# Compressed-block projections of the paged cache: one block-diagonal 128x128 matmul in place of four 64x64 tiles, and loops in place of unrolled rounds

## The chip, the core and the metric

One core of a Trainium2 chip runs one inference step of a hybrid decoder layer. TensorE (PE) multiplies, ScalarE (ACT) applies functions, VectorE (DVE) works element by element, GpSimd (POOL) clears and issues DMAs, SyncE (SP) issues DMAs. The time is device microseconds of one execution; lower is better. Times before: 4036.12, 4039.86 and 4055.54 us, median 4039.86.

## The reference

The layer runs a feed-forward half step, a mixing step and a second half step over 1024 prompt tokens and 8 samples of 8 new tokens. Part of the mixing step of the samples is the compression of their cached keys and values: every block of 64 positions of the paged cache becomes one key and one value per head.

```python
def nsa_compress(kb, w1, b1, w2):
    hid = jax.nn.gelu(jnp.einsum('bnphd,pde->bnhe', kb, w1) + b1)
    return hid @ w2

def nsa_prepare(kv4, cmp_w1, cmp_b1, cmp_w2):
    ...
    ck = nsa_compress(blocks[:, :, :, 0], cmp_w1[0], cmp_b1[0], cmp_w2[0])
    cv = nsa_compress(blocks[:, :, :, 1], cmp_w1[1], cmp_b1[1], cmp_w2[1])
```

The sum runs over the 64 positions p of a block and the 64 components d. `w1` is 2 kinds x 64 p x 64 d x 64 e, `w2` is 2 kinds x 64 x 64. A page holds 128 positions, that is two blocks ("halves"), 2 kinds, 2 heads and 64 d. There are 8 samples of 32 pages; the prompt's own 8 pages are compressed with them.

## The kernel before

Every stage is a block of its own with one instruction stream per engine and semaphores between them; a stage begins when the one ahead has ended on all engines. Here the stages are, in order: feed-forward 1, `project` (z = h @ w_in, line 475), `token_rows`, `gates`, `lambda_scale`, `sign`, `compress` (line 883), then attention and the rest.

`compress` works in three rounds of three samples (the third sample of the last round is the prompt). A round is two chunks c of 48 pages. A page lies in SBUF with its 128 positions on the partitions: positions of the first block on partitions 0 to 63, those of the second on 64 to 127; along a partition lie (kind, head, d). One matmul takes one d: the moving operand is `pages[half, c, :, kind, :, d]`, 48 pages x 2 heads = 96 columns, each 64 fp32 values (256 bytes) from the next; the stationary one is the 64x64 slice of `w1` for this d and kind. For each d there are four such matmuls, one per kind and half (line 938). A half picks the array's rows (input partitions), a kind its columns (output partitions), so each of the four has a 64x64 quarter of the array of its own. The 64 matmuls over d add up in PSUM. An fp32 matmul is recorded in the trace as two weight loads and two matmuls (passes).

When a chunk is multiplied, one gelu of ACT (line 973) reads both PSUM banks of the chunk; when both chunks are, `project_blocks` multiplies by `w2` (lines 950 and 954), and VectorE copies the result to `ckT` and `cv`. SP, ACT and POOL each load a third of a chunk's pages (`load_pages`, 16 DMAs of 128 KB), into the buffer of a chunk as soon as PE has multiplied it. The first chunk's pages are loaded in `gates`. `w1` is loaded in `project`, by SP, between its fifth and sixth round of weights (line 492); `w2` and `b1` at the start of `compress`, by ACT, ahead of ACT's page loads. PE starts after these two.

## Time and profile before

| | |
|---|---|
| times of three runs | 4036.12, 4039.86, 4055.54 us |
| median | 4039.86 us |
| profiled execution's own time | 4055.54 us |
| its span | 4054.0 us |
| mean granted clock of PE | 0.917 |
| `compress`, from PE's first matmul of line 938 to its last of line 954 | 1565.5 to 1739.0 us |

The profile is of the slowest of the three runs. A span runs from the first to the last instruction. PEld is the weight load of PE, recorded apart. A granted clock of 1.00 is 2.4 GHz, 0.50 is 1.2 GHz. A row's form, as `64*64 64x96 f32`, reads: stationary 64 rows by 64 columns, moving 64 partitions by 96 columns. Where several matmuls run together, each has its own record, and a group's busy time counts overlapping records once.

### The profile page before, as it was taken

The numbers are of one execution on the slowest core, as the hardware profiler recorded it, in microseconds if no ns is written. First come the engines' busy times: TensorE is split into PE (matmuls) and PEld (weight loads), VectorE is DVE, ScalarE is ACT, GpSimd is POOL, SyncE is SP. The second block draws the span as 40 slices with busy tenths as digits, with TensorE's granted clock in tenths as the row PEclk, the third lists the DMA queues.
The fourth block names the chain that finished last, engine by engine and source line by source line (L and its number), as shares of the span: only waits on it lengthen the run. The fifth ranks groups of instructions, "written<-read, shape, count | busy, mean of one in ns | idle before, by whom it ended". The sixth has DMA issues, their size and how long they took to land. (4 is left out here: it accounts for less than half of the span.)

```text
span 4054.0 us, 67670 instructions
## 1 busy us (share of the span) xinstructions
PE 3445.4 (85%) x25898; PEld 3109.4 (77%) x25898; DVE 1446.3 (36%) x2761; ACT 1075.6 (27%) x2093; POOL 373.0 (9%) x515
## 2 busy tenths in 40 slices
PE   3999999974999945958888878799777599999994
PEld 3999999964999935846665656556776599999994
DVE  5232333353101010024534446566433432333325
ACT  3211122121111110013433335467322221222111
POOL 2000000001000002123323210000001200000001
PEclk7999999987999977979989888799888799999997
DMA  2111111102523256568878731100350111111111
GB/s 81 42 47 36 41 52 41 47 0 87 134 89 91 81 211 193 158 197 303 306 260 303 278 121 32 43 1 1 110 184 10 47 37 46 41 52 41 46 31 44
DMA packets 293731, 402.09 MB, mean 99 GB/s; under 512 B 50021, under 2 KB 222438, under 8 KB 293462
## 3 DMA queue, kind: packets, MB, share of 16 engines
q1 hardware_dynamic: 255958, 309.58, 23.9%
q0 software_dynamic: 24368, 79.26, 5.5%
q10 hardware_dynamic: 13200, 10.65, 0.9%
q8 instruction: 112, 1.84, 0.2%
q14 instruction: 93, 0.76, 0.1%
HBM read 356.11 MB, written 47.27 MB: 100 GB/s over the span
## 5 line engine op out<-in xcount | busy, mean ns | idle before, releaser
L423 PE MATMUL ps<-f_hh,f_wh 128*128 128x364 f32 x2112 | 696.7, 330 | 81.4 <-DVE f_wl L368 81.4
L423 PE MATMUL ps<-f_hl,f_wh 128*128 128x364 f32 x2112 | 696.4, 330 | 0.0
L423 PE MATMUL ps<-f_hh,f_wl 128*128 128x364 f32 x2112 | 696.1, 330 | 0.0
L423 PEld LDWEIGHTS ps<-f_hh,f_wh 128*128 128x128 f32 x2112 | 398.3, 189 | 83.0 <-issue 83.0
L423 PEld LDWEIGHTS ps<-f_hl,f_wh 128*128 128x128 f32 x2112 | 398.8, 189 | 0.0
L423 PEld LDWEIGHTS ps<-f_hh,f_wl 128*128 128x128 f32 x2112 | 398.7, 189 | 0.0
L569 PE MATMUL ps<-pj_hh,pj_wh 128*128 128x364 f32 (+1 forms) x936 | 309.0, 330 | 52.4 <-DVE pj_wl L554 52.4
L443 PE MATMUL ps<-f_uh,f_wl 128*128 128x364 f32 x1056 | 348.3, 330 | 0.0
L443 PE MATMUL ps<-f_ul,f_wh 128*128 128x364 f32 x1056 | 346.3, 328 | 0.0
L443 PE MATMUL ps<-f_uh,f_wh 128*128 128x364 f32 x1056 | 345.7, 327 | 0.0
L368 DVE TENSOR_TENSOR f_wl<-f_raw,f_wh 128x1024 fp32r<-128x1024 f32 x132 | 157.2, 1220 | 506.6 <-ACT f_wh L342 495.9
L398 DVE TENSOR_TENSOR f_f<-ps,f_f 128x1092 f32<-128x1092 f32 x176 | 228.0, 1296 | 267.7 <-PE ps L443 267.7
L569 PE MATMUL ps<-pj_hl,pj_wh 128*128 128x364 f32 (+1 forms) x936 | 308.7, 330 | 0.0
L569 PE MATMUL ps<-pj_hh,pj_wl 128*128 128x364 f32 (+1 forms) x936 | 308.7, 330 | 0.0
L342 ACT ACTIVATE f_wh<-f_raw 128x1024 fp32r<-128x1024 f32 x132 | 134.7, 1054 | 409.8 <-PE ps L443 409.3
L569 PEld LDWEIGHTS ps<-pj_hh,pj_wh 128*128 128x128 f32 (+1 forms) x936 | 174.7, 187 | 54.4 <-DVE pj_wl L554 52.9
L554 DVE TENSOR_TENSOR pj_wl<-pj_raw,pj_wh 128x1024 fp32r<-128x1024 f32 x39 | 47.8, 1226 | 423.8 <-ACT pj_wh L532 423.8
L443 PEld LDWEIGHTS ps<-f_ul,f_wh 128*128 128x128 f32 x1056 | 198.9, 188 | 0.0
L443 PEld LDWEIGHTS ps<-f_uh,f_wl 128*128 128x128 f32 x1056 | 198.8, 188 | 0.0
L443 PEld LDWEIGHTS ps<-f_uh,f_wh 128*128 128x128 f32 x1056 | 198.3, 188 | 0.0
L938 PE MATMUL ps<-pages,w 64*64 64x96 f32 x3072 | 167.6, 403 | 33.3 <-DMA cp_b<-cmp_b 33.3
L1553 ACT ACTIVATE sa_kT<-ps 128x512 f32<-128x512 f32 x200 | 118.4, 592 | 266.5 <-PE ps L1381 265.9
(357 smaller groups left out, 5305.7 us busy)
## 6 DMA issues: line engine op xcount, KB each, us to landing
dpage<-cache_diff_kv SPq DMA_DIRECT2D x256, 512.0 KB, 7.3
f_raw<-ffn_w SPq DMA_DIRECT2D x132, 512.0 KB, 4.4
npage<-cache_nsa_kv POOLq DMA_DIRECT2D x256, 128.0 KB, 5.8
z_scratch<-pj_z POOLq DMA_DIRECT2D x38, 546.0 KB
pj_raw<-w_in SPq DMA_DIRECT2D x38, 512.0 KB, 4.3
pages<-cache_nsa_kv SPq DMA_DIRECT2D x96, 128.0 KB
pages<-cache_nsa_kv POOLq DMA_DIRECT2D x80, 128.0 KB, 5.7
pages<-cache_nsa_kv ACTq DMA_DIRECT2D x80, 128.0 KB, 6.3
```

Of the source, the lines that this page charges most:

```text
L342: act.activation(wh[:, j % 3, :], raw[:, j % 3, :], ACT.Copy).then_inc(w_high, 1)
L368: dve.tensor_tensor(wl[:, j % 3, :], raw[:, j % 3, :], wh[:, j % 3, :].bitcast(F32), ALU.subtract).then_inc(w_split, 1)
L398: dve.tensor_tensor(acc, G.ps[:, s:s + NCH, 0:CH], acc, ALU.add).then_inc(down_added[o % 2], 1)
L423: last = pe.matmul(G.ps[:, s + c, 0:CH], w[a][:, j % 3, k * P:(k + 1) * P], h[b][:, k, c * CH:(c + 1) * CH], start=(k == 0 and n == 0), st ...
L443: last = pe.matmul(G.ps[:, s + c, 0:CH], w[a][:, (4 + m) % 3, o * P:(o + 1) * P], uu[b][:, m, c * CH:(c + 1) * CH], start=(m == 0 and n == ...
L554: dve.tensor_tensor(wl[:, j, :], raw[:, j, :], wh[:, j, :].bitcast(F32), ALU.subtract).then_inc(w_split[j], 1)
L569: last = pe.matmul(G.ps[0:cols, 3 * j + c, 0:CH], w[a][:, j, k * cols:(k + 1) * cols], h[b][:, k, c * CH:(c + 1) * CH], start=(k == 0 and ...
L938: mm = pe.matmul(G.ps[PART[kind], 2 * c + half, 0:chunk * KVH], w1[PART[half], d, PART[kind]], pages[PART[half], c, :, kind, :, d], start= ...
L1553: key_copies(act, g, n, even[i], k_even, lambda dst, src: act.activation(dst, src, ACT.Copy))
```

## The change

- `w1` grows from [128, 64, 128] to [128, 2, 64, 128]: for each kind and d a 128x128 tile with the 64x64 weights twice, at rows and columns 0 to 63 and at rows and columns 64 to 127. The other two quarters are zero; POOL clears them at the start of `project`, and SP waits for that ahead of its four loads.
- A chunk is 2 kinds x 64 d matmuls of 128x128 by 96 columns. The rows of the array are all 128 positions of a page, the output partitions are (half, e). All of one kind come first, then the other; there are two PSUM banks, one per kind, for both chunks.
- The gelu is split by kind: each reads one bank.
- `w2` is laid out as two zero-padded tiles, `w2k` and `w2v`, which POOL clears at the start of `compress`; ACT waits for that and fills them by 6 DMAs, and `b1` by 2. PE waits for all 8. Page loads wait for the clearing as well. The keys' projection can start with the first kind's gelu; its matmuls are 128x128.
- The three rounds are loops on every engine that had them unrolled; the last round, or the last two, stand apart where they differ.

PE in `compress` before: the rows of the program, with how often each stands in a row. `pages` is the chunk's pages, `w` is `w1`, `cp_w` is `w2`, `cp_hid` the gelu's output.

```order
L938 MATMUL ps<-pages,w 64x96 x512
L950 MATMUL ps<-cp_hid,cp_w 64x96 x4
L954 MATMUL ps<-cp_w,cp_hid 32x64 x12
L938 MATMUL ps<-pages,w 64x96 x512
L950 MATMUL ps<-cp_hid,cp_w 64x96 x4
L954 MATMUL ps<-cp_w,cp_hid 32x64 x12
L938 MATMUL ps<-pages,w 64x96 x512
```

The same place after (`cp_w2k` and `cp_w2v` are the two padded tiles):

```order
L946 REGISTER_ALU
L948 MATMUL ps<-pages,w 128x96 x128
L946 REGISTER_ALU
L948 MATMUL ps<-pages,w 128x96 x128
L955 REGISTER_ALU
L960 MATMUL ps<-cp_hid,cp_w2k 128x96 x4
L965 MATMUL ps<-cp_w2v,cp_hid 32x64 x12
L970 REGISTER_ALU
L970 COMPARE_AND_BRANCH
L948 MATMUL ps<-pages,w 128x96 x256
```

512 matmuls a round become 256, each on the whole array; two rounds are a loop, the third stands behind it.

ACT at the start of `compress`, before:

```order
L964 UNCONDITIONAL_BRANCH
L966 DMA cp_w<-cmp_w 128x64
L967 DMA cp_b<-cmp_b 128x1
L875 UNCONDITIONAL_BRANCH
L875 ISA
L876 TENSOR_LOAD pt
```

and after:

```order
L978 UNCONDITIONAL_BRANCH
L987 DMA cp_w2k<-cmp_w 64x64 x4
L987 DMA cp_w2v<-cmp_w 64x64 x2
L989 DMA cp_b<-cmp_b 64x2x1 x2
L879 UNCONDITIONAL_BRANCH
L879 ISA
L880 TENSOR_LOAD pt
```

Two small DMAs ahead of ACT's page loads (which begin with the load of page numbers from `pt`) become eight.

```diff
             [sem(f"{what}{j}") for j in range(2)] for what in ("raw_in", "w_high", "w_split", "z_ready", "z_copied", "z_out"))
-        x_stored, w1_in = sem("x_stored"), sem("w1_in")
+        x_stored, w1_cleared, w1_in = sem("x_stored"), sem("w1_cleared"), sem("w1_in")
         w, h = (wh, wl), (hh, hl)
...
+                sp.wait_ge(w1_cleared, 2)
                 for kind in range(2):
...
                         part = slice(half * HD, (half + 1) * HD)
-                        sp.dma_start(G.w1[part, :, kind * HD:(kind + 1) * HD], G.cmp_w1[kind]).then_inc(w1_in, 16)
+                        sp.dma_start(G.w1[part, kind, :, part], G.cmp_w1[kind]).then_inc(w1_in, 16)
...
         def _(pool):
+            for half in range(2):
+                pool.memset(G.w1[half * HD:(half + 1) * HD, :, :, (1 - half) * HD:(2 - half) * HD], 0.0).then_inc(w1_cleared, 1)
             with pool.Fori(0, rounds) as g:
...
-        w2, b1 = sb("w2", [P, HD]), sb("b1", [P, 1])
+        w2k, w2v, b1 = sb("w2k", [P, 2, KVH, P]), sb("w2v", [P, 2, HD]), sb("b1", [P, 2])
         pages, page_in = G.pages, G.page_in
...
         sem = sem_maker(nc, ctx, "cp")
-        weights_in = sem("weights_in")
-        multiplied, hid_done = ([sem(f"{what}{c}") for c in range(2)] for what in ("multiplied", "hid_done"))
+        cleared, weights_in = sem("cleared"), sem("weights_in")
+        hid_ready, hid_done = sem("hid_ready"), [sem(f"hid_done{kind}") for kind in range(2)]
+        multiplied = [sem(f"multiplied{c}") for c in range(2)]
         c_ready, c_copied = sem("c_ready"), sem("c_copied")
         block = ctx.enter_context(nc.Block())
-        PART = [slice(h * HD, (h + 1) * HD) for h in range(2)]
         def load(eng, which, g, c, s):
-            if g:
-                eng.wait_ge(multiplied[c], g)
+            eng.wait_ge(cleared, 2)
+            eng.wait_ge(multiplied[c], g)
             load_pages(nc, G, eng, which, g, c, s)
...
         def _(pool):
+            pool.memset(w2k[:], 0.0).then_inc(cleared, 1)
+            pool.memset(w2v[:], 0.0).then_inc(cleared, 1)
             load(pool, mybir.EngineType.Pool, 0, 1, 2)
-            for g in range(1, rounds - 1):
+            with pool.Fori(1, rounds - 1) as g:
                 for c in range(2):
...
             load(sp, mybir.EngineType.SP, 0, 1, 0)
-            for g in range(1, rounds):
+            with sp.Fori(1, rounds) as g:
                 for c in range(2):
...
                     pe.wait_ge(page_in[c][s], g * (16 * share) + (16 * share, 0, 16)[s if last else 0])
-                if g:
-                    pe.wait_ge(hid_done[c], g)
-                for d in range(HD):
-                    for kind in range(2):
-                        for half in range(2):
-                            mm = pe.matmul(G.ps[PART[kind], 2 * c + half, 0:chunk * KVH], w1[PART[half], d, PART[kind]], pages[PART[half], c, :, kind, :, d],
-                                           start=(d == 0), stop=(d == HD - 1))
+                for kind in range(2):
+                    pe.wait_ge(hid_done[kind], g * 2 + c)
+                    for d in range(HD):
+                        mm = pe.matmul(G.ps[:, kind, 0:chunk * KVH], w1[:, kind, d, :], pages[:, c, :, kind, :, d],
+                                       start=(d == 0), stop=(d == HD - 1))
+                        if d == HD - 1 and kind == 0:
+                            mm.then_inc(hid_ready, 1)
                 mm.then_inc(multiplied[c], 1)
             def project_blocks(g):
-                if g:
-                    pe.wait_ge(c_copied, g)
-                for c in range(2):
-                    pe.wait_ge(hid_done[c], g + 1)
+                pe.wait_ge(hid_done[0], g * 2 + 2)
+                pe.wait_ge(c_copied, g)
                 for half in range(2):
-                    keys = G.ps[:, 4, 0:2 * npages].rearrange("d (a b) -> d a b", b=2)[:, :, half]
+                    keys = G.ps[:, 2, 0:2 * npages].rearrange("d (a b) -> d a b", b=2)[:, :, half]
                     for h in range(KVH):
-                        pe.matmul(keys[PART[h]], w2[PART[0], :], hid[PART[0], half, :, h], start=True, stop=True)
+                        pe.matmul(keys, w2k[:, half, h, :], hid[:, 0, :, h], start=(h == 0), stop=(h == KVH - 1))
+                pe.wait_ge(hid_done[1], g * 2 + 2)
                 for s in range(trio):
...
                         for h in range(KVH):
-                            last = pe.matmul(G.ps[half * PAGES:(half + 1) * PAGES, 5, s * P + h * HD:s * P + (h + 1) * HD],
-                                             hid[PART[1], half, s * PAGES:(s + 1) * PAGES, h], w2[PART[1], :], start=True, stop=True)
+                            last = pe.matmul(G.ps[half * PAGES:(half + 1) * PAGES, 3, s * P + h * HD:s * P + (h + 1) * HD],
+                                             hid[:, 1, s * PAGES:(s + 1) * PAGES, h], w2v[:, half, :], start=True, stop=True)
                 last.then_inc(c_ready, 1)
-            pe.wait_ge(weights_in, 16 * 2)
-            for g in range(rounds):
+            pe.wait_ge(weights_in, 16 * 8)
+            with pe.Fori(0, rounds - 1) as g:
                 hidden(g, 0)
-                hidden(g, 1, last=(g == rounds - 1))
+                hidden(g, 1)
                 project_blocks(g)
+            hidden(rounds - 1, 0)
+            hidden(rounds - 1, 1, last=True)
+            project_blocks(rounds - 1)
...
         def _(act):
-            act.dma_start(w2[:], G.cmp_w2.rearrange("k e d -> (k e) d")).then_inc(weights_in, 16)
-            act.dma_start(b1[:], G.cmp_b1).then_inc(weights_in, 16)
+            act.wait_ge(cleared, 2)
+            for kind in range(2):
+                for half in range(2):
+                    part = slice(half * HD, (half + 1) * HD)
+                    for h in range(KVH):
+                        dst = w2k[part, half, h, h * HD:(h + 1) * HD] if kind == 0 else w2v[part, half, :]
+                        if kind == 0 or h == 0:
+                            act.dma_start(dst, G.cmp_w2[kind]).then_inc(weights_in, 16)
+            for half in range(2):
+                act.dma_start(b1[half * HD:(half + 1) * HD, :], G.cmp_b1).then_inc(weights_in, 16)
             def gelu(g, c):
-                act.wait_ge(multiplied[c], g + 1)
-                if g:
+                for kind in range(2):
+                    ready, count = ((hid_ready, g * 2 + c + 1), (multiplied[c], g + 1))[kind]
+                    act.wait_ge(weights_in, 16 * 8)
+                    act.wait_ge(ready, count)
                     act.wait_ge(c_ready, g)
-                act.activation(hid[:, :, c * chunk:(c + 1) * chunk, :], G.ps[:, 2 * c:2 * c + 2, 0:chunk * KVH].rearrange("p b (a h) -> p b a h", h=KVH),
-                               ACT.Gelu_apprx_tanh, bias=b1[:]).then_inc(hid_done[c], 1)
+                    act.activation(hid[:, kind, c * chunk:(c + 1) * chunk, :], G.ps[:, kind, 0:chunk * KVH].rearrange("p (a h) -> p a h", h=KVH),
+                                   ACT.Gelu_apprx_tanh, bias=b1[:, kind:kind + 1]).then_inc(hid_done[kind], 1)
             load(act, mybir.EngineType.Activation, 0, 1, 1)
-            act.wait_ge(weights_in, 16 * 2)
-            for g in range(rounds - 2):
+            with act.Fori(0, rounds - 2) as g:
                 for c in range(2):
...
         def _(dve):
-            for g in range(rounds):
+            with dve.Fori(0, rounds) as g:
                 dve.wait_ge(c_ready, g + 1)
-                dve.tensor_copy(G.ckT[:, g * trio:(g + 1) * trio, :], G.ps[:, 4, 0:2 * npages].rearrange("p (s b) -> p s b", s=trio))
-                dve.tensor_copy(G.cv[:, g * trio:(g + 1) * trio, :], G.ps[0:2 * PAGES, 5, 0:trio * P].rearrange("p (s b) -> p s b", s=trio)
+                dve.tensor_copy(G.ckT[:, bass.ds(g * trio, trio), :], G.ps[:, 2, 0:2 * npages].rearrange("p (s b) -> p s b", s=trio))
+                dve.tensor_copy(G.cv[:, bass.ds(g * trio, trio), :], G.ps[0:2 * PAGES, 3, 0:trio * P].rearrange("p (s b) -> p s b", s=trio)
                                 ).then_inc(c_copied, 1)
...
     G.w_in, G.w_out, G.w_up_nsa, G.w_up_diff = a["w_in"], a["w_out"], a["w_up_nsa"], a["w_up_diff"]
-    G.cmp_w1, G.cmp_w2, G.cmp_b1 = a["cmp_w1"], a["cmp_w2"], a["cmp_b1"].rearrange("k (e o) -> (k e) o", o=1)
+    G.cmp_w1, G.cmp_w2, G.cmp_b1 = a["cmp_w1"], a["cmp_w2"], a["cmp_b1"].rearrange("k e -> e k")
     G.cache_nsa, G.cache_diff, G.win, G.page_table = a["cache_nsa_kv"], a["cache_diff_kv"], a["state_win_kv"], a["page_table"]
...
-            G.w1 = shelf.enter_context(nc.sbuf_tensor("w1", [P, HD, 2 * HD], F32, side="right"))
+            G.w1 = shelf.enter_context(nc.sbuf_tensor("w1", [P, 2, HD, 2 * HD], F32, side="right"))
             project(nc, G)
...
```

## Rows read from the trace of the kernel before

**Rows 1.** The page, part 1: busy us (share of the span) and instructions of each engine.
```profile
PE 3445.4 (85%) x25898; PEld 3109.4 (77%) x25898; DVE 1446.3 (36%) x2761; ACT 1075.6 (27%) x2093; POOL 373.0 (9%) x515
```

**Rows 2.** Waits, 1530 to 1750 us: who waited <- for whom: us, times, longest.
```profile
ACT cp_hid L973 <- PE ps L938: 139.9, 5, 29.5
...
PE ps L938 <- DMA cp_b<-cmp_b: 33.3, 1, 33.3
...
PE ps L950 <- ACT cp_hid L973: 1.9, 3, 0.6
```

**Rows 3.** Timeline of PE, 1560 to 1741 us: start us, length us, instructions, [idle before].
```profile
1565.53 55.93 PE L938 MATMUL ps<-pages,w 64*64 64x96 f32 x1024 [33.32 <-DMA cp_b<-cmp_b]
1622.10 0.56 PE L950 MATMUL ps<-cp_hid,cp_w 64*64 64x96 f32 x8 [0.64 <-ACT cp_hid L973]
1622.58 0.89 PE L954 MATMUL ps<-cp_w,cp_hid 64*32 64x64 f32 x24
```

**Rows 4.** Three stretches, line 938: length, PE and PEld busy, clock, DMA share, GB/s.
```profile
1566.00:1570.00 4.00, 4.00 (x80) 4.00 (x78) 0.50 0.67 169
1575.00:1585.00 10.00, 10.00 (x192) 8.98 (x188) 1.00 1.08 349
1700.00:1710.00 10.00, 10.00 (x192) 8.23 (x186) 1.00 0.01 2
```

**Rows 5.** Groups by form, line 938 and 950 from 1571 us: busy us, mean ns | idle.
```profile
L938 PE MATMUL ps<-pages,w 64*64 64x96 f32 x2976 | 162.3, 403 | 0.0
...
L950 PE MATMUL ps<-cp_hid,cp_w 64*64 64x96 f32 x24 | 1.7, 253 | 1.9 <-ACT cp_hid L973 1.9
...
L973 ACT ACTIVATE cp_hid<-ps,cp_b 128x192 f32<-128x192 f32 x6 | 2.6, 426 | 139.9 <-PE ps L938 139.9
```

**Rows 6.** Timeline of PE, 2163 to 2165.5 us.
```profile
2164.21 1.06 PE L1444 MATMUL ps<-dpage,sa_pdT 128*32 128x128 f32 x32
```

**Rows 7.** Timeline of PE, 1960 to 1962 and 2546 to 2549 us.
```profile
1960.47 1.75 PE L1470 MATMUL ps<-sa_join_n,sa_on 128*128 128x64 f32 x14
...
2546.66 1.50 PE L770 MATMUL ps<-pd_v,pd_aT 128*128 128x128 f32 x12
```

**Rows 8.** Timeline of ACT's DMA issues, 1562 to 1582 us, and the page, part 6.
```profile
1563.02 0.35 ACTq L966 DMA_DIRECT2D cp_w<-cmp_w  x1
1563.40 0.46 ACTq L967 DMA_DIRECT2D cp_b<-cmp_b  x1
...
1566.65 15.09 ACTq L879 DMA_DIRECT2D pages<-cache_nsa_kv  x16
...
pages<-cache_nsa_kv ACTq DMA_DIRECT2D x80, 128.0 KB, 6.3
```

**Rows 9.** Groups by form, POOL's memsets.
```profile
L332 POOL MEMSET f_f<- 128x8736 f32 x2 | 14.8, 7377 | 1.5 <-POOLq L55 1.5
...
L1055 POOL MEMSET ss_q<- 128x512 f32 x1 | 0.5, 524 | 68.9 <-POOLq L55 68.9
...
L1319 POOL MEMSET sa_qn<- 128x128 f32 x1 | 0.2, 204 | 0.0
```

**Rows 10.** Timeline of PE, 2571 to 2574 us, and the stretch with its clock (0.50).
```profile
2571.30 2.96 PE L1841 MATMUL ps<-ckT,pn_q 64*128 64x16 f32 x26 [14.14 <-DMA pn_q<-z_scratch]
...
2571.50:2574.00 2.50, 2.50 (x26) 2.50 (x26) 0.00 (x0) 0.00 (x0) 0.00 (x0) 0.50 1.07 361
```

**Rows 11.** Timeline of SP, PE and POOL, 950 to 992 us.
```profile
955.90 8.06 SPq L489 DMA_DIRECT2D x_scratch<-xT_before  x8
964.72 28.39 SPq L500 DMA_DIRECT2D pj_raw<-w_in  x5
...
974.24 0.67 PE L569 MATMUL ps<-pj_hh,pj_wh 128*128 128x364 f32 x1 [52.37 <-DVE pj_wl L554]
...
991.16 0.73 POOL L521 DMA_DIRECT2D z_scratch<-pj_z  x1 [36.51 <-ACT pj_z L537]
```

**Rows 12.** The page, part 5: line 423, busy us, mean ns | idle before, releaser.
```profile
L423 PE MATMUL ps<-f_hh,f_wh 128*128 128x364 f32 x2112 | 696.7, 330 | 81.4 <-DVE f_wl L368 81.4
```

## The prediction

> **What bounds the kernel now.** The page first: TensorE (PE) is busy 85% of the span of 4054.0 us [rows 1], so what lengthens a stretch of PE work lengthens the run, unless PE was waiting in it. The change touches two stages, the projection into z (lines 475 to 574) and `compress`. The waits of the stretch 1530 to 1750 us [rows 2] say who leads in `compress`: ScalarE (ACT) waits 139.9 us for PE, PE waits once for a DMA (33.3 us, ahead of the stage's first matmul) and otherwise 1.9 us in all for ACT. The page loads never hold it up. So the stage is as long as its PE stream.
>
> PE's order in time [rows 3] shows the first of three like rounds: 1024 recorded matmuls of line 938 in 55.9 us, and 2.0 us more to the end of the projection. An fp32 matmul is recorded as two passes, so 1024 records are two chunks of 256 matmuls. Without the last pass's tail of 0.4 us a chunk takes (55.93 - 0.40) / 2 = 27.77 us. There are 64 d, two passes and four 64x64 tiles: 128 sets of four passes that run together, 217 ns a set. The rows by stretch [rows 4] show how firm this is: 192 records in 10 us (184 starts, 54 ns each, 217 a set) with 349 GB/s of DMA beside them and with 2 GB/s, and 80 records in 4 us at a granted clock of 0.50, the same pace. A pace that neither the 1.2 nor the 2.4 GHz level nor the DMA alters is not that of the array.
>
> **What would set it.** Three rows for comparison. Line 950 has the same form, 64*64 with 96 columns, and is recorded at 253 ns where line 938 has 403 [rows 5]; its operand lies 8 bytes apart, that of line 938 256 bytes (`pages[.., d]` with 64 d of 4 bytes). Four tiles at once are not dear in themselves: line 1444 runs four 128*32 tiles over 128 adjacent columns, 32 records in 1.06 us, (1.06 - 0.27) / 7 = 113 ns a set [rows 6]. So I put the 217 down to the read of the moving operand in large strides.
>
> The Trainium skill says the same ("SBUF — State Buffer", Door 1: The DMA port swizzle): reads that stay in a 16-byte line run at full rate, and each step to a new line is penalised. The factor of 403 to 253 agrees with it in kind.
>
> **The change, part by part.** The block-diagonal weights make one 128*128 matmul out of the two halves, so a chunk has 64 d times 2 kinds times 2 passes = 256 passes one after the other instead of 128 sets. The pass period p decides: a chunk is 256 p, break-even with 27.77 us at p = 108 ns.
>
> - p from below: line 1470 (128*128, 64 adjacent columns) does 14 records in 1.75 us, (1.75 - 0.28) / 13 = 113 ns each, and line 770 (128 columns) 12 in 1.50 us, (1.50 - 0.28) / 11 = 111 [rows 7]. Half the columns, the same pace: the load of a 128-column fp32 weight sets it. I write 111.
> - p from above: 217, if one strided pass over 128 partitions costs what a set costs now.
> - What I take: in a set each partition is read by two streams and the weight loads are 64 columns wide, about 111 / 2 = 55 ns. I read 217 as 160 for the read (1.67 ns a column) plus one load that a slow read does not let through. With one stream in place of two, and the wider load (107) beside a read of 160, a pass takes 160 + 5 = 165 ns. This is a choice in the middle, nearest to the only strided row; 111 and 217 are kept as cases.
>
> Six chunks: 6 x (256 x 0.165 - 27.77) = 6 x 14.47 = 86.8 us.
>
> Start of the stage. PE waits for the last small weight DMA [rows 8]: ACT issues w at 1563.02 and b at 1563.40 us, PE starts at 1565.53. Now POOL first clears 128x512 and 128x128 (0.52 + 0.20 us [rows 9]), then ACT issues 8 DMAs instead of 2: 6 more at the 0.40 to 0.46 us that two take, 2.6 us. Together 3.3 to 3.4 us, all in front of PE: 3.4. Behind these DMAs on ACT's queue stand its 16 page loads for chunk (0,1), 1566.65 to 1581.7; they land 6.3 us later [rows 8], at 1588, and chunk (0,1) begins at 1565.53 + 27.77 = 1593.3, so 5 us of cover stay, and more with longer chunks. SP's and POOL's loads move by under 1 us. If that cover went, the lateness would be at most those 3.4 us once.
>
> Half clock. PE ran at 0.50 from 1566 to 1570 us, at 1.00 by 1575, and paid nothing for it [rows 4]; a 128-column load pays: line 1841, 26 records (13 pairs) in 2.96 us at 0.50, (2.96 - 0.37) / 12 = 216 ns a load [rows 10]. In some 5.2 us from the stage's start, 24 passes, that is 24 x (0.216 - 0.165) = 1.2 us.
>
> Round ends. Keys become 4 matmuls of 128 columns, 8 passes x 111 = 0.9 us for 0.56, but they start without the last gelu (0.43 us [rows 5]), which moves beside them; values stay 24 records. I take +0.2 us a round, 0.6.
>
> Costed at nothing. POOL's two clearings of w1, 8192 elements a partition each, take 2 x 6.9 us by 7377 ns for 8736 [rows 9]. They run from 956 to 970 us, while PE and VectorE wait for the first weights (PE starts at 974.24, POOL's first store is at 991.16 [rows 11]); SP's new wait for them stands behind ten weight loads, of which the fifth is issued at 993 us, and holds nothing. The w1 load keeps its four DMAs and row lengths. The loops in place of unrolled code: in the feed-forward loops 2112 matmuls of line 423 have 81.4 us of idle time ahead of them, all of it waiting for the first f_wl [rows 12], none at a jump. Twelve half-size gelus instead of six lie beside PE.
>
> Sum: 86.8 + 3.4 + 1.2 + 0.6 = 92.0 us. Against the profiled run's own 4055.54 us (span 4054.0) that is 4147.5; that run is the highest of three, the median is 4039.86, so the forecast is 4132 us, +2.3%.
>
> **The rivals.**
> - The weight load stays the pace (p = 111): a single stream is read as fast as the array takes it, because today's 217 comes from two strided streams and the loads contending for the same partitions. For it: the 217 is the same at both clocks, as a shared port would make it. Against: 1444 has four streams without loss. 6 x (28.42 - 27.77) = 3.9, start 3.4, half clock 24 x 0.105 = 2.5, ends 0.6: +10 us, 4050. With the load not fully hidden, half way at p = 138: 45.4 + 5.8, +51 us, 4091.
> - The strided pass keeps its 217 ns, and four tiles at a time become one. For it: no row shows one such stream faster. 6 x (55.55 - 27.77) = 166.7, + 4.0: 4211.
> - The other side, faster: the array keeps the same stationary tile flowing and a pass costs only its columns, 96 x (113 / 128) = 85 ns by line 1444. 6 x (21.76 - 27.77) = -36.1, + 5.5 for the start, the ends and 1.5 of half clock: 4009. It decides from p under 92 ns. Against: lines 1470 and 770 stay at 111 with 64 and with 128 columns.
>
> The Trainium skill speaks against the change ("TensorEngine Tiling (Array Packing)", Overview): a contraction of 64 or less and an output of 64 or less are worth up to a factor of two each, as four independent 64x64 tiles. By that rule alone 128 sets become 256 passes of the same length, and the stage doubles. That is the 217 case.
>
> **How the numbers follow.** Forecast (p about 150 to 185; 4108 to 4163) 0.41; p = 111 up to 118, 0.22; p near 138, 0.13; p = 217, 0.18; faster 0.06. About 0.5% (20 us) is what a measurement here can tell from no change; it is reached at p = 118. So faster 0.06, within 0.5% 0.22, slower 0.72. The range 4045 to 4213 holds all but the faster case, since the price of a single strided stream is open between 111 and 217 and both ends have weight.
>
> **What would show it.** In the changed profile: matmuls of line 948 as 128*128 128x96, 512 records a round; their count over the busy time is p, which decides everything (84 us a round at 165, 57 at 111, 111 at 217). First matmul about 3.4 us later after the last small DMA; no wait of PE for pages; the gap between rounds about 2 us; PE's first matmul of the projection still near 974 us. I am wrong if p lies outside 150 to 185, or if the stages before and after move by more than a few microseconds.

## The result, and the profile after

The changed kernel takes 4134.26 us (median of 4 runs, 4130.06 to 4143.33), the kernel before 4042.89 us beside it (4 runs, 4036.12 to 4055.54): a ratio of 1.0234, 95% interval 1.0217 to 1.0252. The change costs some 91 us, and 4132 us was forecast. The sum came out, but two of its parts did not: the reason given for the 165 ns, and the start of the stage. The profiled run took 4130.0 us (span 4128.0).

TensorE's (PE's) order in time in the compression of the changed kernel, to be laid beside [rows 3]; columns: start us, length us, engine, line, operands and form, records, [idle before]:

```profile
1570.17 86.34 PE L948 MATMUL ps<-pages,w 128*128 128x96 f32 x512 [40.47 <-DMA cp_b<-cmp_b]
1656.33 1.05 PE L960 MATMUL ps<-cp_hid,cp_w2k 128*128 128x96 f32 x8
1657.31 0.89 PE L965 MATMUL ps<-cp_w2v,cp_hid 128*32 128x64 f32 x24
1658.14 85.28 PE L948 MATMUL ps<-pages,w 128*128 128x96 f32 x512
...
1745.04 85.29 PE L948 MATMUL ps<-pages,w 128*128 128x96 f32 x512
...
1831.13 0.89 PE L965 MATMUL ps<-cp_w2v,cp_hid 128*32 128x64 f32 x24
```

Half as many records as in [rows 3], one after the other instead of four at a time. The second round's 512 passes take (85.28 - 0.34) / 511 = 166 ns each. The same line in three stretches (length, PE and PEld busy, granted clock, DMA share, GB/s), the answer to [rows 4]:

```profile
1575.00:1585.00 10.00, 10.00 (x62) 10.00 (x62) 1.00 1.04 337
1700.00:1710.00 10.00, 10.00 (x62) 10.00 (x61) 1.00 0.47 147
1570.00:1574.00 4.00, 3.83 (x18) 3.84 (x19) 0.50 1.05 358
```

Equal pace with 337 and with 147 GB/s beside it, 3.83 / 18 = 213 ns at the half clock. The group of the line by form (busy us, mean ns | idle before, releaser) and the waits (us in total, times, longest):

```profile
L948 PE MATMUL ps<-pages,w 128*128 128x96 f32 x1536 | 256.9, 344 | 40.5 <-DMA cp_b<-cmp_b 40.5
```
```profile
DVE ckT L1015 <- PE ps L965: 271.4, 3, 99.2
ACT cp_hid L997 <- PE ps L948: 212.9, 10, 22.8
...
PE ps L948 <- DMA cp_b<-cmp_b: 40.5, 1, 40.5
```

The stage is still as long as its PE stream: everybody waits for PE, PE waits once, at the start, for a small DMA. One group holds the loss: 256.9 us busy, where the three rounds of line 938 were 55.93 [rows 3], 55.81 and 55.83, together 167.6. The kernel before, rounds 2 and 3 and the last projection:

```profile
1623.40 55.81 PE L938 MATMUL ps<-pages,w 64*64 64x96 f32 x1024
...
1681.15 55.83 PE L938 MATMUL ps<-pages,w 64*64 64x96 f32 x1024
...
1738.10 0.89 PE L954 MATMUL ps<-cp_w,cp_hid 64*32 64x64 f32 x24
```

The last VectorE operation ahead of the stage, before and after, from which the stage is measured here:

```profile
1562.19 0.16 DVE L2544 TENSOR_TENSOR sgn_d<-sgn_d,c_component 128x1 f32<-128x1 f32 x1
```
```profile
1559.05 0.16 DVE L2567 TENSOR_TENSOR sgn_d<-sgn_d,c_component 128x1 f32<-128x1 f32 x1
```

Where the time went, from the end of that operation (1562.35 us before, 1559.21 after) to the end of the third projection (1738.99 and 1832.02): 176.6 us before, 272.8 after, **+96.2 us**. That is +89.3 for the pages' passes (256.9 - 167.6; 1.06 of it, 86.34 - 85.28, at the half clock), +7.8 for the start, and -0.9 for the three round ends (4.9 us between and after the rounds, where it was 5.9).

### The profile page after: what moved, and what is told of

It is laid out like the page before. It is cut to its first block and busy times, and to the rows that moved or that the text cites. A ratio compares the mean times of both kernels' runs of the same rounds, so it can differ in the third digit from the quotient of the medians.

```text
span 4128.0 us, 64673 instructions
## 1 busy us (share of the span) xinstructions
PE 3512.5 (85%) x24362; PEld 3201.1 (78%) x24362; DVE 1445.6 (35%) x2761; ACT 1076.1 (26%) x2099; POOL 387.4 (9%) x519
## 5 line engine op out<-in xcount | busy, mean ns | idle before, releaser
L948 PE MATMUL ps<-pages,w 128*128 128x96 f32 x1536 | 256.9, 344 | 40.5 <-DMA cp_b<-cmp_b 40.5
L948 PEld LDWEIGHTS ps<-pages,w 128*128 128x128 f32 x1536 | 256.0, 208 | 40.8 <-issue 40.6
```

The lines of the kernel that those rows point to most:

```text
L948: mm = pe.matmul(G.ps[:, kind, 0:chunk * KVH], w1[:, kind, d, :], pages[:, c, :, kind, :, d], start=(d == 0), stop=(d == HD - 1))
```

## The experiments

Ten kernels ran. Where no interval is given, the total is one run's, and the verdict rests on its trace.

### 1. The changed kernel on adjacent columns

```
-    mm = pe.matmul(..., w1[:, kind, d, :], pages[:, c, :, kind, :, d],
+    flat = pages[:, c, :, :, :, :].rearrange("p a k h n -> p (a k h n)")
+    mm = pe.matmul(..., w1[:, kind, d, :], flat[:, kind * 6144 + d * 96:kind * 6144 + d * 96 + 96],
```

> The changed kernel, but each matmul of the compression reads 96 adjacent values (4 bytes apart) of the chunk instead of 96 values 256 bytes apart; the compressed keys and values are therefore not the reference's. Theory (the large stride prices the pass): the pass falls from 166 to the weight load's 111 ns, a round from 85 to 57 us, the stage by 84 us. Rival (the full-array form itself, its zero-padded weights or 96 columns cost 166): the pass stays at 166, the time at about 4134 us.

4055.21 us, 79 less than the changed kernel's median. PE's timeline, second round:

```profile
1633.06 57.41 PE L949 MATMUL ps<-pages,w 128*128 128x96 f32 x512
```

(57.41 - 0.28) / 511 = 112 ns a pass, the pace of [rows 7]. So 54 of the 166 ns are the stride. And without any stride the block-diagonal form still does not pass the strided four tiles (4055.21 us, with 4036.43 for the kernel before beside it; its passes take 174.4 us against 167.6). Its floor is the pace of [rows 7], which does not depend on the columns streamed (64 or 128). That this is the load of a 128-column weight is argued from those rows and from the half clock, where a pass takes 213 ns and a load 216 [rows 10]; no run takes the load away.

### 2. Eight strides in one kernel

```
+    STEP = {(0, 0, False): 2, (0, 1, False): 4, (1, 0, False): 8, (1, 1, False): 16,
+            (0, 0, True): 1, (0, 1, True): 3, (1, 0, True): 32, (1, 1, True): 64}
...
+    mm = pe.matmul(..., w1[:, kind, d, :], flat[:, first:first + 95 * step + 1:step],
```

The keys are (chunk, kind, last round); the steps are in elements of 4 bytes.

> The changed kernel with another distance between the 96 columns in each chunk and kind (output not the reference's): in the two looped rounds 8, 16, 32 and 64 bytes for (chunk 0 kind 0), (0,1), (1,0), (1,1), in the last round 4, 12, 128 and 256 bytes. Theory (a step to a new 16-byte line costs two reads' time): 4, 8 and 12 bytes give 111 to 125 ns a pass, 16 bytes and more all give 166. Rival (a price that grows with the distance, or comes from the page's layout in banks): 16 and 32 bytes lie clearly under 166 and only 128 and 256 reach it.

4117.62 us. Stretches of 10 us within each combination, in the order 8, 16, 32, 64 bytes, then 4, 12, 128, 256 bytes (columns as above):

```profile
1577.00:1587.00 10.00, 10.00 (x92) 10.00 (x91) 1.00 0.94 304
1590.00:1600.00 10.00, 10.00 (x60) 10.00 (x60) 1.00 0.01 2
1612.00:1622.00 10.00, 10.00 (x59) 10.00 (x58) 1.00 0.70 217
1634.00:1644.00 10.00, 10.00 (x63) 10.00 (x62) 1.00 0.03 9
1739.00:1749.00 10.00, 10.00 (x92) 10.00 (x92) 1.00 0.59 192
1755.00:1765.00 10.00, 10.00 (x79) 10.00 (x78) 1.00 0.00 0
1770.00:1780.00 10.00, 10.00 (x62) 10.00 (x61) 1.00 0.00 0
1792.00:1802.00 10.00, 10.00 (x62) 10.00 (x61) 1.00 0.00 0
```

With 62 records for 166 ns, 92 are 112 ns (4 and 8 bytes), 79 are 130 (12 bytes), 60, 59, 63, 62 and 62 are 172, 174, 163, 166 and 166 (16 to 256 bytes). The price is full at 16 bytes and lies between 163 and 174 from there, without growing with the distance, so it goes with the step to a new line of 16 bytes. The 12 bytes miss the expectation (111 to 125). Why 16 and 32 bytes are some 8 ns dearer than 64 to 256 is open. This is the rule of the Trainium skill that the prediction used ("SBUF — State Buffer", Door 1: The DMA port swizzle): the trace agrees with "need ≥2 hits per line", since two columns a line cost nothing beside the weight load (a price that stays under the load's 112 ns would not show here). It does not agree with the count of four fp32 that the Trainium skill says one can stride for free there: at a step of three fp32 a pass is already at 130 ns, and at four at the full price.

### 3. Four tiles on adjacent columns

The edit of experiment 1 on the kernel before.

> The kernel before, four 64x64 tiles, with 96 adjacent values as the moving operand (output not the reference's). Theory (stride): a set of four passes falls from 217 ns to 85 (the columns' time) to 111 (two 64-column weight loads in a row), a round from 55.9 to 22 to 29 us, the whole to about 3940 to 3965 us. Rival (four tiles of 64x64 with their own weight loads cost 217 a set whatever is read): the round stays at 55.9 us.

3994.27 us, with 4036.43 us for the kernel before beside it. The group of the line, and two stretches of PE's timeline:

```profile
L939 PE MATMUL ps<-pages,w 64*64 64x96 f32 x3072 | 87.4, 281 | 66.7 <-DMA cp_b<-cmp_b 34.1 <-issue 27.6 <-DMA pages<-cache_nsa_kv 5.0
```
```profile
1626.72 5.40 PE L939 MATMUL ps<-pages,w 64*64 64x96 f32 x128 [3.60 <-issue]
...
1688.13 2.87 PE L939 MATMUL ps<-pages,w 64*64 64x96 f32 x128 [0.59 <-issue]
```

Busy time falls from 167.6 to 87.4 us. The late stretch has a granted clock of 1.00: 32 sets, (2.87 - 0.28) / 31 = 84 ns a set where it was 217. The stride was more than half of the passes' time before the change already. Only 42 us arrive (3940 to 3965 us was expected), as three limits come up from behind. PE waits for pages (5.0 us). After every 128 passes, that is 64 matmuls of the program, it stands still though it waits for nothing (27.6 us). And behind the longer of these gaps the granted clock is down: it is 0.50 from 1627 to 1632 us, where the same 128 passes take 5.40 us. All 768 sets at 84 ns would be 64.5 us, so 23 of the 87.4 us are the lower clock. In experiments 1 and 3 together, four tiles are worth 61 us over the block-diagonal form when neither pays for strides (one run each).

### 4. and 5. Whose reads are in each other's way

Both leave out half of the stage's matmuls. Experiment 4 keeps kind 0 (two tiles, each reading its own 64 partitions):

```
-    for d in range(HD):
-        for kind in range(2):
-            for half in range(2):
+    for d, kind, half in [(0, 1, 0), (0, 1, 1)] + [(d, 0, half) for d in range(HD) for half in range(2)]:
```

> The kernel before without the second kind's sums but for one matmul each (values of the cache are not compressed): two 64x64 tiles run together, on different partitions, so every partition is read by one stream instead of two, in the same large stride. If the 51 ns between the changed kernel's 166 and the old set's 217 come from two streams reading the same partitions, a set of two falls to about 165 ns and the chunk to 21 us. If they come from a weight load that a slow read does not let through in a tiled array, it stays near 217 and the chunk at 27.8 us.

3994.08 us. PE's timeline, first chunk:

```profile
1563.52 21.36 PE L938 MATMUL ps<-pages,w 64*64 64x96 f32 x260 [32.73 <-DMA cp_b<-cmp_b]
```

130 sets of two: (21.36 - 0.34) / 129 = 163 ns a set. Experiment 5 keeps half 0 (two tiles, both reading the same 64 partitions):

```
+    for d, kind, half in [(0, 0, 1), (0, 1, 1)] + [(d, kind, 0) for d in range(HD) for kind in range(2)]:
```

> The kernel before with matmuls of half 0 alone in the loop over d (both kinds; half 1 is cleared by one matmul a kind, so half of the work is left out and the values of half 1 are wrong). Each d then has two matmuls that read the same 64 partitions, in two column tiles, and none that reads the others. With kind 0 alone (two matmuls, each on its own 64 partitions) a set took 164 to 165 ns, and with all four 217. Theory (two matmuls that read one partition's lines at once get in each other's way, and that is the 217 of the four tiles): a set of two takes some 217 ns, a chunk some 14 us (64 sets), and the rounds are bound by the pages' transfers (some 18 us a chunk). Rival (the rows' halves share something, or four matmuls in flight are one too many): a set takes 165 ns, a chunk 10.6 us. Third (the tiles in one column half queue for the write into PSUM): 165 too. By the third and the second the 217 would have no source in the reads.

4049.83 us (4032.3 for the kernel before beside it). The first round, two chunks:

```profile
1564.49 55.92 PE L938 MATMUL ps<-pages,w 64*64 64x96 f32 x520 [33.20 <-DMA cp_b<-cmp_b]
```

260 sets of two: (55.92 - 0.40) / 259 = 214 ns, as long as the whole four-tile work of [rows 3]. (The expectation counted 64 sets a chunk; each matmul has two passes, so there are 128, and the round is as long as before instead of being bound by pages.) The two experiments have the same number of matmuls, weight loads and columns: 163 against 214 ns. Two other differences have to be set aside. The first is the clock. Stretches of 3 us (columns as above), experiment 4 first, then experiment 5:

```profile
1564.00:1567.00 3.00, 3.00 (x42) 3.00 (x40) 0.50 0.52 162
1568.00:1571.00 3.00, 3.00 (x40) 3.00 (x38) 1.00 0.84 285
```
```profile
1592.20:1595.20 3.00, 3.00 (x32) 2.60 (x28) 1.00 0.03 8
1700.00:1703.00 3.00, 3.00 (x32) 3.00 (x30) 0.50 0.02 5
```

Experiment 5 ran most of its stage at a granted clock of 0.50 and experiment 4 most of it at 1.00, but each keeps its own pace at either level, so the clock is not the difference. The second is where the results go: the two tiles of experiment 5 write into one PSUM bank, those of experiment 4 into two. Experiment 3 writes as the kernel before does, two tiles to a bank, and takes 84 ns a set, so a shared bank does not hold a set to 214. What is left is that the two tiles share their partitions, for the columns that stream through and for their weights; that a load twice as wide beside one stream adds only 3 ns (166 in the changed kernel against 163) points to the streams. So the 217 ns of the kernel before are two strided streams out of the same partitions, and the other two tiles, on other partitions, add 3 ns (214 to 217).

That experiment 5 is slower in all than the kernel before (4049.83 against 4032.3 us) is not its compression, which is as long; its sampled attention took 589.9 us, within what experiment 6 shows that stage to vary by.

### 6. The kernel before once more

No edit.

> The kernel before, unchanged: a second profile of it, to see what its stages do from run to run. The two profiles in hand differ by +88.6 us from first to last matmul in the compression and by -14.6 us in the sampled attention behind it, which the change does not touch. Theory (run variation): this profile shows the sampled attention's matmuls (first to last) near 581 us as in the kernel after, not 595.4 as in the first profile of before, and its span is some 15 us shorter. Rival (the changed kernel really shortens that stage, by its other layout or by fewer instructions ahead): 595 us again, and the 14.6 us are to be counted as a gain of the change. The compression should take 171 to 172 us from first to last matmul by either.

4033.85 us, span 4032.3. All matmuls of the sampled attention that read `dpage` (records, durations, first and last start): in the first profile of the kernel before,

```profile
L1444 PE MATMUL ps<-dpage,sa_pdT x2048: 272/273/423, 1799.7 to 2374.4; 128*32 128x128 f32 x187
L1381 PE MATMUL ps<-ident,dpage x1024: 272/273/477, 1779.5 to 2363.4; 128*128 128x128 f32 x171
```

in this one,

```profile
L1444 PE MATMUL ps<-dpage,sa_pdT x2048: 272/273/423, 1798.3 to 2352.9; 128*32 128x128 f32 x187
L1381 PE MATMUL ps<-ident,dpage x1024: 272/273/476, 1778.0 to 2341.9; 128*128 128x128 f32 x171
```

and in the changed kernel,

```profile
L1467 PE MATMUL ps<-dpage,sa_pdT x2048: 272/273/423, 1893.3 to 2453.7; 128*32 128x128 f32 x187
L1404 PE MATMUL ps<-ident,dpage x1024: 272/273/477, 1873.3 to 2442.7; 128*128 128x128 f32 x171
```

From first to last start 594.9, 574.9 and 580.4 us: one and the same kernel differs by 20 us, so the stage that looks 14.5 us shorter after the change is not a gain. What makes it vary is open. Against this second profile the spans differ by 95.7 us. Of that the compression has 96.2 and the stages ahead of it -2.1 (1559.21 against 1561.28 us), which leaves 1.6 us for all that follows.

### 7. The wait for the small weights, where they are used

In the changed kernel:

```
 def project_blocks(g):
+    pe.wait_ge(weights_in, 16 * 8)
...
-pe.wait_ge(weights_in, 16 * 8)
 with pe.Fori(0, rounds - 1) as g:
```

> The kernel after, with TensorE's wait for the eight small transfers (w2, b1) moved from the start of the stage to the projection at the end of each round, where the weights are used. In the kernel after TensorE's first matmul of the stage comes 10.96 us after the end of the sign table's operation, in the kernel before 3.18 us. Theory (the 7.8 us at the start are the memsets, the eight issues of 0.6 us each and the landing of the last): the first matmul comes at the page's semaphore, within some 1 us of where the stage's block begins, and the compression ends some 8 to 10 us earlier; 4134 falls to some 4125. Rival (the second chunk's pages, which are issued behind the eight transfers on ScalarE's queue, end last): TensorE waits for them at its second kind or chunk, and less than 3 us are gained.

4126.54 us. PE's first matmul of the stage, and ScalarE's (ACT's) small transfers beside it:

```profile
1562.23 86.52 PE L948 MATMUL ps<-pages,w 128*128 128x96 f32 x512 [30.90 <-PEq L55]
```
```profile
1562.45 2.49 ACTq L987 DMA_DIRECT2D cp_w2k<-cmp_w  x4
1564.97 2.21 ACTq L987 DMA_DIRECT2D cp_w2v<-cmp_w  x2
...
1567.21 1.33 ACTq L989 DMA_DIRECT2D cp_b<-cmp_b  x2
```

PE starts before the first of them is issued, and no wait for pages appears later. From the same anchor (1561.08 us here) to the end of the third projection (1824.32) it is 263.2 us, 9.6 less than in the changed kernel. The start of the stage was on the path with its whole length.

### 8. Four tiles on adjacent columns, PE's rounds as a loop

Experiment 3 with rounds 0 and 1 in a loop; one 128x96 matmul ahead of each chunk and each projection carries the waits.

```
-for g in range(rounds):
+with pe.Fori(0, rounds - 1) as g:
     hidden(g, 0)
-    hidden(g, 1, last=(g == rounds - 1))
+    hidden(g, 1)
     project_blocks(g)
+hidden(rounds - 1, 0)
+hidden(rounds - 1, 1, last=True)
+project_blocks(rounds - 1)
```

> The kernel before with adjacent values in the pages (other values are multiplied than the reference's) as in the run where the stage came down to 3994 us, but with TensorE's rounds 0 to 6 as a loop in place of unrolled code; one 128x96 matmul of 0.11 us is added ahead of each chunk and each projection to hold the waits. In the unrolled one TensorE stood still with no wait every 128 matmuls, 27.6 us in all. Theory (the next instructions are not there yet, and a loop's body of 500 matmuls a round is fetched just as the unrolled code is): the gaps stay, each matmul burst 2.87 us per 128, the total 3990 to 4000 us. Rival (a loop keeps its instructions, or fetches them ahead): the gaps go, the total falls to some 3970 us. If the loop costs something at its end, there are up to some us more a round. The same run answers what the loop form in the changed kernel costs by itself: by theory nothing.

3998.22 us (the expectation names rounds 0 to 6; there are three, and 0 and 1 are in the loop). PE's timeline at the loop's jump:

```profile
1610.90 0.89 PE L955 MATMUL ps<-cp_w,cp_hid 64*32 64x64 f32 x24
1615.36 0.71 PE L934 MATMUL ps<-w 128*128 128x96 f32 x2 [3.56 <-issue]
...
1620.88 5.25 PE L939 MATMUL ps<-pages,w 64*64 64x96 f32 x128 [3.03 <-issue]
1626.53 2.87 PE L939 MATMUL ps<-pages,w 64*64 64x96 f32 x128 [0.39 <-issue]
```

The gaps stay, in the loop as in unrolled code (the burst of 5.25 us stands behind one, as in experiment 3), and at the jump stands one of 3.56 us. The unrolled code waited 2.87 us for pages at that place, so what the jump adds to the time is not shown. In the changed kernel no such gap is to be seen at the jump (1657.31 + 0.89 = 1658.20, and the next round starts at 1658.14), so there the loops cost nothing.

### 9. and 10. A version that re-lays the pages first

VectorE (DVE) copies each quarter of a chunk so that the 96 values of one d lie side by side, and the four tiles of the kernel before read that buffer. The work is complete. The core of the edit to the kernel before (experiment 9):

```
+SL = 4
+turned = sb("turned", [P, SL, 2, HD // 4, chunk * KVH])
...
+src = pages[:, c, :, kind, :, i * 16:(i + 1) * 16]
+dst = turned[:, i, kind, :, :].rearrange("p d (a h) -> p a h d", h=KVH)
+if kind == 0:
+    cp = dve.tensor_copy(dst, src)
+else:
+    cp = dve.tensor_copy(dst.rearrange("p a h d -> p d a h"), src.rearrange("p a h d -> p d a h"))
...
-w1[PART[half], d, PART[kind]], pages[PART[half], c, :, kind, :, d],
+w1[PART[half], d, PART[kind]], turned[PART[half], q % SL, kind, d % 16, :],
...
-eng.wait_ge(multiplied[c], g)
+eng.wait_ge(filled, 4 * (2 * (g - 1) + c + 1))
```

> The kernel before, with the whole of its work, and one step more: VectorE, which does little in the compression, copies each quarter of a chunk (16 values of d, both kinds) from the pages to a buffer in which the 96 values of one d lie side by side, and TensorE reads that buffer; page loads wait for VectorE's copies instead of TensorE's matmuls. Kind 0 is copied in the pages' order (reads of 16 neighbours, writes 384 B apart), kind 1 in the buffer's order (reads 256 and 512 B apart, writes side by side). Theory (TensorE's price is the read of one new 16-byte line for each column, 1.67 ns, and is gone once the columns lie side by side): passes of four take 90 ns as in the run with adjacent values; the stage, 171.5 us before, comes to 128 to 150 us, limited by the page transfers, the code fetch and the copies (12288 values a chunk and partition; at one value a cycle of 1 ns 13 us, under the 18 us of the transfers), and the total to 3994 to 4020 us. Rival (VectorE pays for lines as TensorE does, 1.67 ns a value or more for one or both orders): a copy of 1536 values takes 2.6 us or more in place of 1.6, 20.5 us a chunk, the stage some 135 to 145 us, the total 4000 to 4015; which of the two orders pays tells what to mend. Third (VectorE's and TensorE's reads and the transfers' writes of the same partitions collide): copies above 3 us and passes above 90 ns, no gain on 4035.

3998.49 us. The re-laying copies, kind 0 in the pages' order (line 1011), kind 1 in the buffer's (line 1013), and PE's group:

```profile
L942 PE MATMUL ps<-cp_turned,w 64*64 64x96 f32 x3072 | 82.2, 270 | 77.0 <-DVE cp_turned L1013 56.2 <-issue 20.7
...
L1011 DVE COPY cp_turned<-pages 128x1536 f32<-128x1536 f32 x24 | 36.3, 1514 | 57.6 <-DMA pages<-cache_nsa_kv 56.8 <-PEq L55 0.8
L1013 DVE COPY cp_turned<-pages 128x1536 f32<-128x1536 f32 x24 | 35.6, 1485 | 0.0
```

VectorE pays for lines in neither order: 1536 values in 1.5 us. PE's 167.6 us of busy time become 82.2, again with bursts behind gaps at the lower clock (64.5 us at 84 ns a set). What holds the stage now is the pages (VectorE waits 56.8 us for them) and gaps with no wait (20.7). In the last kernel ScalarE issues its page loads ahead of the gelu, not behind it, and the projections and copies of a round move back by a chunk:

```
 for c in range(2):
-    gelu(g, c)
     load(act, mybir.EngineType.Activation, g + 1, c, 1)
+    gelu(g, c)
...
 hidden(g, 0)
+if g:
+    project_blocks(g - 1)
 hidden(g, 1, last=(g == rounds - 1))
-project_blocks(g)
...
+project_blocks(rounds - 1)
```

> The kernel with VectorE's re-laying, all copies in the buffer's order, and the page loads issued earlier: on ScalarE each load of pages stands ahead of the gelu of the same chunk, not behind it, TensorE's projection of a round follows the next round's first chunk, and VectorE's copies of the projected blocks follow the re-laying. In the first version the third and the fifth chunk's pages came late: VectorE waited 56.8 us for pages in the stage, as ScalarE issued its third of them only after the gelu (1588.96 where the buffer was free at 1575.2, 1617.91 where it was free at 1605.3). Theory (that order is what holds the transfers back; they moved 337 to 348 GB/s when they ran and stood idle between): 12 us for each of two or three chunks, some 25 us in all, are shortened to at most the transfers' own 18 us a chunk, so the stage ends 10 to 25 us earlier than 1699, and the total comes to 3975 to 3990 us, 1.1 to 1.5% below the kernel before. Rival (TensorE's instruction fetch is what is short, and it is slower while the pages move): the waits for VectorE become gaps with no wait of the same length, the end stays within 5 us and the total at 3994 to 4000 us. A gelu behind the issues of its queue (12 to 15 us) that TensorE waits for would show as a wait on cp_hid at the projections or a bank.

4001.91 us (median of 5 runs, 3996.89 to 4007.37), 0.9904 of the kernel before, 95% interval 0.9877 to 0.9932: 1.0% faster than before and 3.2% below the changed kernel (4001.91 / 4134.26). Against the version just above it brought nothing in all (3998.49 us, one run) and 4 us in the traces: from the last VectorE operation ahead of the stage to the end of the third projection it is 135.5 and 131.1 us. The 10 to 25 us of the theory are missed, and the rival holds in the main. The same groups:

```profile
L942 PE MATMUL ps<-cp_turned,w 64*64 64x96 f32 x3072 | 84.9, 274 | 72.2 <-DVE cp_turned L1010 41.9 <-issue 30.3
...
L1010 DVE COPY cp_turned<-pages 128x1536 f32<-128x1536 f32 x48 | 68.9, 1514 | 47.0 <-DMA pages<-cache_nsa_kv 42.6 <-PE ps L942 3.5 <-PEq L55 0.8
```

PE waits 14 us less for VectorE and stands still 10 us more without a wait, so most of the time that the earlier loads won turned into gaps.

## Why the prediction was right, and where not

- **Where the time is decided.** Right. PE leads the stage before and after; the waits show it.
- **p.** 165 ns forecast, 166 measured; the passes cost 88.2 us more at the full clock (89.3 less the 1.1 of the half clock) where 86.8 stood. But **the step that divided the 217 failed**: "160 for the read (1.67 ns a column) plus one load that a slow read does not let through". In experiment 4 a set with its loads takes 163 ns, and 214 in experiment 5 with just as many loads. What stands on top of the 163 is the second stream out of the same partitions (51 ns), and no load. The clock speaks against the load as well: a 128-column load takes 216 ns at the half clock where 111 is the pace at the full one [rows 10, rows 7], and 128 passes of the four tiles on adjacent columns 5.40 us where it is 2.87 (experiment 3), but the 217 are the same at both [rows 4], which does not fit a load in the sum. The "+ 5" in 160 + 5 had no row behind it. That the rest happened to be 55 by my reckoning and 51 by contention is luck. The half of the step that carried over is right: one strided stream costs 1.7 ns a column (163 / 96), and with a 128-column load and 128 partitions it is only 3 ns more (166 against 163).
- **The rivals.** The case of p = 111 had the right mechanism for the 217 (two streams contend) and the wrong conclusion, that one stream alone would be free. The 217 case fell, by the same finding: one of two streams goes, and 51 ns with it. The rule on packing of the Trainium skill ("TensorEngine Tiling (Array Packing)", Overview: a factor of two each for short contraction and short output) would double the stage's passes' time; the trace shows 167.6 to 256.9, a factor of 1.53. Packing the kinds is paid for here by their shared partitions. With adjacent columns it is 87.4 against 174.4 us of busy time, a factor of two, but 23 of the 87.4 us are the lower clock. At a granted clock of 1.00 it is 84 ns a set against two passes of 112, a factor of 2.7, which is more than that rule's two.
- **The faster case** needed p below 92; experiment 1 puts the floor of this form at 112. (Its 1.5 us for the half clock do not follow from the sum's own rule, 24 x (0.216 - 0.085) = 3.1; nothing rests on that.)
- **Start of the stage: mis-sized, 3.4 forecast, 7.8 measured.** The memsets were right (first issue 1.36 us after the anchor instead of 0.67: +0.7). The issues were not: eight take 5.14 us, 0.64 each and not 0.43 (+4.3 where 2.6 stood). And one term was missing: the last transfer lands 4.5 us after its issue ends (1565.71 to 1570.17), where it was 1.7 ([rows 8]: 1563.86 to 1565.53), +2.8. ScalarE's queue shows the first part and SyncE's the likely cause of the second:

```profile
1560.57 2.48 ACTq L987 DMA_DIRECT2D cp_w2k<-cmp_w  x4
1563.09 1.27 ACTq L987 DMA_DIRECT2D cp_w2v<-cmp_w  x2
1563.56 8.36 SPq L883 DMA_DIRECT2D pages<-cache_nsa_kv  x9
...
1564.39 1.32 ACTq L989 DMA_DIRECT2D cp_b<-cmp_b  x2
```

  The last two small transfers are issued behind the first page loads of SyncE, 128 KB each; before, both small ones were ahead of all page loads. That the landing is late for this reason is argued, not shown: no run had the small transfers in the other order, and they are also more (six of 16 KB for the weights in place of one of 32 KB), which could delay the last by itself. That the wait is worth its whole length is shown (experiment 7).
- **Half clock.** 1.2 us forecast, 1.06 measured, 213 ns a pass where 216 stood.
- **Round ends.** +0.2 us each forecast, -0.3 measured. Keys take 1.05 us where 0.9 stood, but they start with no wait at all: the 0.6 us for the gelu ahead of them are gone from the path, and the sum had given back too little for that.
- **Costed at nothing.** Held. POOL's clearing of w1 took 13.89 us from 954.14 us, and PE's first matmul of the projection stands at 972.44 (974.24 before, [rows 11]). Page loads never made PE wait; loops and the twelve gelus cost nothing.
- **Other stages.** "More than a few microseconds" would have counted against me, and the sampled attention moved by 14.5; experiment 6 shows that the kernel before moves as much by itself.

The terms that missed are +4.4 for the start (7.8 for 3.4), +1.4 for the passes, -0.1 for the half clock and -1.5 for the ends, together the 4.2 by which the stage's growth of 96.2 lies over the 92.0 of the sum. The medians differ by 91 to 94 us (4134.26 less 4042.89 or 4039.86), and the runs of the kernel before spread over 19 us, so the forecast of 4132 lies as close to 4134.26 as it does partly by that spread. All 24 runs of the changed kernel on record lie between 4130.0 and 4149.5 us, with a median of 4138.0.

## What to carry to other kernels

Ask of every moving operand how many of its columns share a 16-byte line, and how many tiles read one partition at once; in this kernel these two set the pace at either clock, and the shape of the tiles came third. Merging tiles into a block-diagonal matmul removes the second stream (51 ns a set) and doubles the number of passes (166 each), so it would have needed a pass under 108 ns, which not even adjacent columns gave. An idle engine that lays the operand out again is the better remedy; after it, look for the next limits, since 83 us less of busy PE (167.6 to 84.9) brought only 37 us of time (4038.85 to 4001.91).

## What the runs showed of the hardware

- **A line price with a step.** fp32 passes of 96 columns over 128 partitions: 112 ns at 4 and 8 bytes between columns, 130 at 12, 163 to 174 from 16 to 256 bytes (experiment 2).
- **Two slow streams out of the same partitions share.** 192 strided columns in 214 ns, where one stream needs 163 for 96: each is slower, both together are not twice as slow. Two more streams on the other partitions add 3 ns (217). Both paces are the same at granted clocks of 0.50 and 1.00.
- **PE stands still without a wait once a set of four passes takes 84 ns.** It stops after every 128 passes with their loads, 0.6 us when nothing else moves (experiment 3, last row) and for longer while pages are transferred (3.60 us in experiment 3, 3.03 us and, at a jump, 3.56 us in experiment 8); at 217 ns a set the gaps do not appear. The page's part on queues for the last kernel, 1560 to 1700 us (packets, MB, share of 16 engines), has a queue for instructions among the DMA queues:

```profile
q8 instruction: 25, 0.41, 1.2%
```

  0.41 MB / 25 = 16 KB a packet, and 3072 passes are 24 bursts of 128. That one packet is one such burst, so that PE waits for its instructions, and that the packet is slow because it shares the engines with the pages, fits these counts and the gaps' size, but no run here isolates it.
- **VectorE is indifferent to the stride** in copies of 1536 fp32 values: 1514 ns with reads side by side and writes 384 bytes apart, 1485 ns with it the other way round (experiment 9), and 1514 ns for all copies the other way round (experiment 10).
- **The granted clock can fall while PE is recorded as busy throughout.** In experiment 5 it was 1.00 from 1592.2 to 1595.2 us and 0.50 from 1596 us to the end of the round, with two strided tiles running and no gap in the timeline; the kernel before, with four, was at 1.00 there (1595 to 1605 us).
